# A two-layer streaming encoder on 8 cores: the memory tokens' second load and some orders moved, and the output stored in one whole-row transfer

## The chip, the cores and the metric

One Trainium2 chip, one program on its 8 cores. The metric is the device time in microseconds of the slowest core. A profile is one execution; it gives the span of each core (first to last instruction), and every time below is counted from the start of that core's span.

## What is computed

Everything is float32. Two layers work on 512 prompt tokens and 64 sample tokens of width 1024, with 256 memory tokens beside them:

```
for i in range(2):
    h = rmsnorm(x, pre_norm[i])
    mk, mv = split(rmsnorm(mem, mem_norm[i]) @ w_mem_kv[i])        # 256 memory tokens, 512 + 512 columns
    q, k, v, qm, z = split(h @ w_in)                               # one joint projection
    o = stick_breaking(q, k, v) if i == 0 else window_attention(q, k, v, bias, sinks)
    om = softmax(qm mk^T / sqrt(128)) mv                           # 4 heads
    x = x + rmsnorm((concat(o, om) * silu(z)) @ w_out[i], post_norm[i])
```

Layer 0 has 12 heads of stick-breaking attention (an exponential of suffix sums), layer 1 has 24 heads over a window of 128 tokens plus the own 64, with a learned bias and sinks. Besides x, the new keys and values of all three attentions are outputs.

## The kernel before

**Who does what.** Cores 0 to 6 are prompt cores: each owns 64 prompt tokens, and carries 192 tokens (its own and the two chunks before) through layer 0, because layer 1 looks back 128. Core 7 is the sample core: it owns the 64 sample tokens and the first prompt chunk, 128 in all. Both bodies are in one program (`emit` is called for each shape, and every engine branches on the core's kind).

**Weights as a stream.** The weights are a list of 128-column tiles of 512 KB. SyncE (SP) loads them in order into `w_in`, a ring of 6 slots on prompt cores. The loop over `w` waits, before it issues tile `w`, until TensorE (PE) is done with tile `w - 6` (`last_use`). On prompt cores the first 88 tiles are multiplied in a split form: ScalarE (ACT) rounds a tile to fp32r (`split_hi`, L1237, into `w_hi`), VectorE (DVE) or GpSimd (POOL) subtracts to get the remainder (`split_lo`, L1536 or L710, into `w_lo`, in place in the ring), and PE adds hi x hi, lo x hi and hi x lo. From tile 88 on (layer 1) the tiles are used raw, in pairs of 1 MB, `w1`.

**The order of each engine is written out by hand.** Each engine runs its list strictly in order and waits on semaphores, so a wait holds up all that stands behind it on that engine. The stages that the change touches:

- The start: ACT alternates `split_hi`, `round_x` (rounding of the tokens) and `square_x` (squares for the norm).
- The end of layer 0: PE works through the output projection, `out` 0 to 7, of two tiles each (T_OUT0 = 64 is the first; the tiles are sorted so that tiles 64 to 71 serve `out` 0 to 3 and then `out` m has tiles 64 + 2m and 65 + 2m). Behind every `out` m, ACT copies one half from PSUM (`y_copied`), DVE adds the other half (L1751), ACT squares (L1240), and then each engine runs what `hi_behind[m]` and `lo_behind[m]` list as splits of the tiles T_OUT0 + n. Tiles 80 to 87 are layer 1's memory keys and values.
- The memory tokens' second load (`mt`, 1 MB) is issued by SP at `mem_again`. ACT rounds it (`round_mem`, `mh_hi`, L1262) in two halves, behind `out` 4 and behind `out` 5; DVE makes the remainders (`mem_rest`, `mh_lo`, L1508) as `rest_behind` says. PE then projects the memory keys `mk` 0 of layer 1: all hi x hi, all lo x hi, and then hi x lo, which waits for each `mh_lo`.
- Layer 1: `layer1_order` gives one order for PE, ACT and DVE of projections (q1, z1), their transposes (q1t, z1t), the attention's steps (s, n, t, v) and the three steps of the sigmoid gate. Gate steps 1 and 2 of DVE hand to ACT, and step 3 (L1856) waits for ACT's last exponential.
- The end: DVE adds the normed output to `x_res` in two halves. ACT stores the first and SP the second (L578). On prompt cores each store writes 64 of 128 columns of `out_y`, runs of 256 bytes.

## Time and profile before

| | |
|---|---|
| time, median of 3 runs (lowest to highest) | 462.17 us (461.69 to 464.72) |
| time of the profiled execution | 462.77 us |
| span of its slowest core (core 4) | 461.2 us |
| span of the fastest core (core 7, the sample core) | 445.0 us |
| PE, DVE, ACT, POOL busy | 95%, 63%, 40%, 29% of the span |
| weights and other reads from HBM | 82.18 MB, 188 GB/s over the span |

The profiled execution took 1.6 us more than the span of its slowest core. It is 0.6 us above the median of the three runs. Busy shares are means over the span; the stages differ, and so do the cores.

### The profile page before, as it was taken

The numbers are of one execution on the slowest core, as the hardware profiler recorded it, in microseconds if no ns is written. First come the engines' busy times: TensorE is split into PE (matmuls) and PEld (weight loads), VectorE is DVE, ScalarE is ACT, GpSimd is POOL, SyncE is SP. The second block draws the span as 40 slices with busy tenths as digits, with TensorE's granted clock in tenths as the row PEclk, the third lists the DMA queues.
The fourth block names the chain that finished last, engine by engine and source line by source line (L and its number), as shares of the span: only waits on it lengthen the run. The fifth ranks groups of instructions, "written<-read, shape, count | busy, mean of one in ns | idle before, by whom it ended". The sixth has DMA issues, their size and how long they took to land.

```text
span 461.2 us, 8745 instructions; the slowest of 8 cores (445.0 to 461.2 us)
## 1 busy us (share of the span) xinstructions
PE 440.2 (95%) x3082; PEld 394.9 (86%) x3082; DVE 292.1 (63%) x514; ACT 186.8 (40%) x307; POOL 133.4 (29%) x60
## 2 busy tenths in 40 slices
PE   5989999999999999999999999999997999999993
PEld 3989999997999889999999999999996998665672
DVE  3888511344985778777788777788658751365523
ACT  4775312254142444544454543445565200034311
POOL 0000444497232833566433665330000000000000
PEclk9999999999999999999999999999997999999997
DMA  7997222477022632664433244354894899999921
GB/s 206 284 335 237 94 92 93 142 224 228 2 92 89 224 103 100 204 230 161 147 131 103 105 149 137 104 179 120 295 297 181 253 335 339 339 355 315 318 112 29
DMA packets 28556, 86.27 MB, mean 187 GB/s; under 512 B 5348, under 2 KB 8476, under 8 KB 28252
## 3 DMA queue, kind: packets, MB, share of 16 engines
q1 hardware_dynamic: 24692, 83.95, 55.5%
q10 hardware_dynamic: 3816, 1.70, 1.4%
q8 instruction: 27, 0.44, 0.4%
q14 instruction: 21, 0.17, 0.1%
HBM read 82.18 MB, written 4.64 MB: 188 GB/s over the span
## 4 chain that ended last, share of the span: by engine, by line
PE 73%; DVE 10%; DMA 7%; ACT 4%; issue 3%; SPq 1%; DVEq 0%; ACTq 0%
PE ps L729 72%; DMA w_in<-weights 7%; PE ps L732 2%; DVE prompt_sig L1640 1%; ACT prompt_w_hi L1237 1%; DVE prompt_w_lo L1536 1%; ACT prompt_prob L1455 1%; DVE prompt_carry L1717 1%; DVE prompt_sig L1641 1%; DVE prompt_sb_e L1700 1%; DVE prompt_sp_lo L1713 1%; SPq L587 1%; DVE prompt_bias L1824 1%; DVE prompt_yT L1496 1%; DVE prompt_mh_lo L1508 0%
## 5 line engine op out<-in xcount | busy, mean ns | idle before, releaser
L710 POOL TENSOR_TENSOR prompt_w_lo<-w_in,prompt_w_hi 128x1024 fp32r<-128x1024 f32 x56 | 133.2, 2406 | 178.3 <-ACT prompt_w_hi L1237 99.8
L729 PE MATMUL ps<-prompt_h,prompt_w_hi 128*128 128x384 f32 (+1 forms) x448 | 135.5, 376 | 0.0
L1237 ACT ACTIVATE prompt_w_hi<-w_in 128x1024 fp32r<-128x1024 f32 x87 | 90.0, 1051 | 54.3 <-DMA w_in<-weights 54.2
L729 PE MATMUL ps<-prompt_h,prompt_w_lo 128*128 128x192 f32 (+1 forms) x352 | 102.1, 290 | 0.0
L729 PEld LDWEIGHTS ps<-prompt_h,prompt_w_hi 128*128 128x128 f32 x448 | 83.3, 188 | 7.8
L729 PEld LDWEIGHTS ps<-prompt_h,prompt_w_lo 128*128 128x128 f32 x352 | 66.8, 190 | 4.6
L729 PE MATMUL ps<-prompt_w_hi,prompt_h 128*128 128x256 f32 x384 | 68.9, 281 | 0.7 <-DVE prompt_w_lo L1536 0.7
L729 PEld LDWEIGHTS ps<-prompt_w_hi,prompt_h 128*128 128x128 f32 x384 | 59.3, 188 | 1.3 <-issue 1.3
L729 PE MATMUL ps<-prompt_w_lo,prompt_h 128*128 128x256 f32 x192 | 54.1, 282 | 0.0
L1536 DVE TENSOR_TENSOR prompt_w_lo<-w_in,prompt_w_hi 128x1024 fp32r<-128x1024 f32 x31 | 38.2, 1247 | 11.1 <-ACT prompt_w_hi L1237 10.7
L729 PE MATMUL ps<-prompt_u,prompt_w_hi 128*128 128x384 f32 x128 | 37.1, 362 | 0.3 <-DVE prompt_w_lo L1536 0.3
L729 PEld LDWEIGHTS ps<-prompt_w_lo,prompt_h 128*128 128x128 f32 x192 | 36.1, 188 | 0.0
L729 PE MATMUL ps<-prompt_w,prompt_h 128*64 128x256 f32 (+4 forms) x320 | 35.7, 358 | 0.0
L729 PEld LDWEIGHTS ps<-prompt_w,prompt_h 128*64 128x64 f32 (+1 forms) x320 | 24.2, 142 | 10.1 <-issue 1.8
L729 PE MATMUL ps<-prompt_u,prompt_w_lo 128*128 128x192 f32 x128 | 32.1, 251 | 0.0
L1640 DVE TENSOR_SCALAR prompt_sig<-prompt_sig 128x192 f32<-128x192 f32 x12 | 27.1, 2262 | 6.2 <-ACT prompt_sig L1384 6.2
L1599 DVE TENSOR_SCALAR prompt_sb_v<-ps,prompt_token_rstd 128x256 f32<-128x256 f32 x24 | 11.1, 480 | 29.9 <-PE ps L729 25.0
L1381 ACT ACTIVATE prompt_sb_e<-ps 128x704 f32<-128x704 f32 x12 | 9.1, 761 | 48.6 <-PE ps L729 48.6
L729 PEld LDWEIGHTS ps<-prompt_u,prompt_w_hi 128*128 128x128 f32 x128 | 24.0, 188 | 0.6 <-issue 0.5
L729 PEld LDWEIGHTS ps<-prompt_u,prompt_w_lo 128*128 128x128 f32 x128 | 24.4, 191 | 0.0
L1455 ACT ACTIVATE prompt_prob<-prompt_prob,prompt_stat 128x192 f32<-128x192 f32 x12 | 5.3, 443 | 38.6 <-DVE prompt_stat L1883 38.6
L729 PE MATMUL ps<-prompt_mh_lo,prompt_w_hi 128*128 128x256 f32 x64 | 17.3, 314 | 3.4 <-DVE prompt_mh_lo L1508 3.4
(194 smaller groups left out, 702.3 us busy)
## 6 DMA issues: line engine op xcount, KB each, us to landing
w_in<-weights SPq DMA_DIRECT2D x87, 512.0 KB, 5.1
prompt_w<-weights SPq DMA_DIRECT2D x26, 1024.0 KB, 19.4
prompt_x_tok<-x SPq DMA_DIRECT2D x4, 512.0 KB, 12.3
bias_full<-bias_rows ACTq DMA_DIRECT2D x12, 96.0 KB
prompt_bias<-bias_full SPq DMA_DIRECT2D x1, 1152.0 KB, 21.7
mem_tok<-mem SPq DMA_DIRECT2D x2, 512.0 KB, 5.9
out_mk<-prompt_mem_kT SPq DMA_DIRECT2D x2, 512.0 KB, 14.0
out_mv<-prompt_mem_v SPq DMA_DIRECT2D x2, 512.0 KB, 14.1
```

Of the source, the lines that this page charges most:

```text
L587: sp.dma_start(x_tok[:, ks, :], a["x"][:, ks, 0:NK]).then_inc(S(f"x_in{q}"), 16)
L710: G.tensor_tensor(w_lo[:, s, :, :], w_in[:, s, :, :], w_hi[:, s, :, :].bitcast(F32), ALU.subtract).then_inc(S("w_lo_done"), 1)
L729: return nc.tensor.matmul(out, lhs, rhs, start=start, stop=True, skip_group_check=True)
L732: return nc.tensor.transpose(out, in_, ident[0:rows, 0:rows])
L1237: A(w_hi[:, w % RING, :, :], w_in[:, w % RING, :, :], ACT.Copy).then_inc(S("w_hi_done"), 1)
L1381: A(e[:, :], flat[:, 0:SB], ACT.Exp).then_inc(S("a_done"), 1)
L1455: A(prob1[:, c % 2, t, 0:KEYS], prob1[:, c % 2, t, 0:KEYS], ACT.Exp, bias=stat[:, s, 1, t:t + 1], accum_out=stat[:, s, 2, t:t + 1])
L1496: return V.scalar_tensor_tensor(out=dst[:, k, :], in0=src[:, k, :], scalar=gains[:, g, l, k:k + 1], in1=r, op0=ALU.mult, op1=ALU.mult)
L1536: V.tensor_tensor(w_lo[:, s, :, :], w_in[:, s, :, :], w_hi[:, s, :, :].bitcast(F32), ALU.subtract).then_inc(S("w_lo_done_v"), 1)
L1599: done(V.tensor_scalar(vtok[:, t, g * 2 * P:(g + 1) * 2 * P], ps[:, bank(name), 0:2 * P], rs_tok[:, t:t + 1], None, ALU.mult), name)
L1640: chain(V.tensor_scalar(sigma, sigma, 1.0, None, ALU.add))
L1641: chain(V.reciprocal(sigma, sigma))
```

## The change

Six edits, all in the prompt body but for the last and for the place of the wait in the second:

1. `mem_again` is T_OUT0 + 13 instead of T_OUT0 + 14.
2. The memory load is issued ahead of the wait for the ring slot of tile `mem_again`, not behind it. So the load stands right behind tile 76 in SP's queue and ahead of tile 77; it stood behind tile 77.
3. `hi_behind`: the split of tile 79 (T_OUT0 + 15) moves from behind `out` 4 to behind `out` 5.
4. `mem_rest`: two of the eight behind `out` 5, and six behind `out` 6 ahead of the split of tile 81, instead of four and four, each behind the splits. At the start ACT rounds tile 7 ahead of `square_x(0)`, and `square_x(1)` stands ahead of tile 8 instead of behind tile 9.
5. Gate step 3 of layer 1 is held back to the next round of the order, behind that round's evacuations.
6. DVE adds the output into a tile of its own, `y_out` (8 x 128 per partition, common to both bodies, over the bias), whose second half it zeroes on prompt cores. SP stores it in one transfer of 512 KB, 4 KB per partition, behind the branch. ACT stores nothing at the end.

```diff
-            self.mem_again = T_OUT0 + 14
+            self.mem_again = T_OUT0 + 13
-        self.hi_behind = ((9,), (10,), (11,), (12, 13), (14, 15), (16,), (17, 18), (19,))
+        self.hi_behind = ((9,), (10,), (11,), (12, 13), (14,), (15, 16), (17, 18), (19,))
-        self.rest_behind = {5: (0, 1, 2, 3), 6: (4, 5, 6, 7)}
...
         if not sh.past:
+            order.append(held)
             order += [("n", u) for u in scored if u != last]
...
-        order.append(gates[2])
+        if sh.past:
+            order.append(gates[2])
+        held = gates[2]
...
-    def store_out(eng, half):
-        ks = slice(half * KT // 2, (half + 1) * KT // 2)
-        eng.wait_ge(S("x_new"), 2 + half + 1)
-        eng.dma_start(a["out_y"][:, ks, 0:NO], x_res[:, ks, NQ - NO:NQ]).then_inc(S("y_stored"), 16)
+    def store_out(eng):
+        eng.wait_ge(S("x_new"), 4)
+        eng.dma_start(a["out_y"], y_out[:, :, :]).then_inc(S("y_stored"), 16)
...
+            if w == sh.mem_again:
+                if not sh.past:
+                    sp.wait_ge(S("o_ready"), SBH)
+                sp.dma_start(mt[:, :, :], a["mem"]).then_inc(S("mem_in"), 16)
             use = last_use(w - sh.ring)
             if use[0] == "half":
                 sp.wait_ge(S("half_used"), use[1] + 1)
             else:
                 projected(sp, use)
-            if w == sh.mem_again:
-                if not sh.past:
-                    sp.wait_ge(S("o_ready"), SBH)
-                sp.dma_start(mt[:, :, :], a["mem"]).then_inc(S("mem_in"), 16)
...
         round_x(1)
+        split_hi(7)
         square_x(0)
-        split_hi(7)
         round_x(2)
         round_x(3)
+        square_x(1)
         split_hi(T_V)
         split_hi(T_V + 1)
-        for q in range(1, 4):
+        for q in range(2, 4):
             square_x(q)
...
+            if m == 6:
+                mem_rest(1, range(2, KT))
             for w in sh.lo_behind[m]:
                 split_lo(T_OUT0 + w)
-            if m in sh.rest_behind:
-                mem_rest(1, sh.rest_behind[m])
+            if m == 5:
+                mem_rest(1, range(2))
...
+        if NO < 2 * CHUNK:
+            V.memset(y_out[:, :, NO:2 * CHUNK], 0.0)
...
-            V.tensor_tensor(res, res, y1[:, ks, :], ALU.add).then_inc(S("x_new"), 1)
+            V.tensor_tensor(y_out[:, ks, 0:NO], res, y1[:, ks, :], ALU.add).then_inc(S("x_new"), 1)
```

## Rows read from the trace of the kernel before

**Rows 1.** Spans and mean granted clock of five cores

```profile
core 0: 454.9 us, clock 0.996
core 1: 460.1 us, clock 0.988
core 2: 460.6 us, clock 0.986
...
core 4: 461.2 us, clock 0.986
...
core 6: 457.8 us, clock 0.990
```

**Rows 2.** PE timeline, cores 0, 2, 2, 4, 6: start, us, instruction, idle before

```profile
346.25 1.55 PE L729 MATMUL ps<-prompt_mh_lo,prompt_w_hi 128*128 128x256 f32 x4 [1.28 <-DVE prompt_mh_lo L1508]
...
341.24 0.41 PE L729 MATMUL ps<-prompt_u,prompt_w_hi 128*128 128x384 f32 x1 [1.44 <-DVE prompt_w_lo L1536]
...
350.44 1.55 PE L729 MATMUL ps<-prompt_mh_lo,prompt_w_hi 128*128 128x256 f32 x4 [2.00 <-DVE prompt_mh_lo L1508]
...
350.01 1.74 PE L729 MATMUL ps<-prompt_mh_lo,prompt_w_hi 128*128 128x256 f32 x4 [3.43 <-DVE prompt_mh_lo L1508]
...
347.85 1.15 PE L729 MATMUL ps<-prompt_mh_lo,prompt_w_hi 128*128 128x256 f32 x3 [1.02 <-DVE prompt_mh_lo L1508]
```

**Rows 3.** Stretch 344:358, cores 0, 2, 4: busy, clock, DMA share, GB/s

```profile
344.00:358.00 14.00, 12.61 (x99) 11.87 (x98) 12.27 (x24) 6.83 (x10) 0.00 (x0) 1.00 0.90 312
...
344.00:358.00 14.00, 11.89 (x78) 11.15 (x77) 11.83 (x22) 7.81 (x13) 0.00 (x0) 0.88 0.61 211
...
344.00:358.00 14.00, 10.57 (x64) 10.07 (x63) 11.76 (x22) 7.40 (x12) 0.00 (x0) 0.76 0.53 188
```

**Rows 4.** ACT timeline of core 4, and last the memory's wait on core 2

```profile
330.84 1.06 ACT L1237 ACTIVATE prompt_w_hi<-w_in 128x1024 fp32r<-128x1024 f32 x1 [0.28 <-DMA w_in<-weights]
...
332.85 0.36 ACT L1240 ACTIVATE prompt_y_sq<-prompt_yT 128x192 f32<-128x192 f32 x1 [0.74 <-DVE prompt_yT L1751]
...
335.22 1.71 ACT L1262 ACTIVATE prompt_mh_hi<-mem_tok,gains 128x256 fp32r<-128x256 f32 x4 [2.01 <-DMA mem_tok<-mem]
...
336.99 1.71 ACT L1262 ACTIVATE prompt_mh_hi<-mem_tok,gains 128x256 fp32r<-128x256 f32 x4 [2.45 <-DMA mem_tok<-mem]
```

**Rows 5.** DVE timeline of core 4: a split, four remainders

```profile
337.99 1.22 DVE L1536 TENSOR_TENSOR prompt_w_lo<-w_in,prompt_w_hi 128x1024 fp32r<-128x1024 f32 x1 [4.10 <-ACT prompt_w_hi L1237]
...
349.38 1.67 DVE L1508 SCALAR_TENSOR_TENSOR prompt_mh_lo<-mem_tok,gains,prompt_mh_hi 128x256 fp32r<-128x256 f32 x4
```

**Rows 6.** SP timeline of core 4: issues

```profile
320.50 5.20 SPq L582 DMA_DIRECT2D w_in<-weights  x4
327.75 0.33 SPq L636 DMA_DIRECT2D mem_tok<-mem  x1
```

**Rows 7.** Stretch 324:332 on cores 2 and 4, columns as before

```profile
324.00:332.00 8.00, 8.00 (x58) 8.00 (x57) 5.06 (x8) 4.49 (x8) 0.00 (x0) 1.00 0.90 262
...
324.00:332.00 8.00, 8.00 (x58) 8.00 (x57) 5.12 (x8) 5.28 (x9) 0.00 (x0) 1.00 0.88 291
```

**Rows 8.** Layer 1 on core 4: DVE gate step 3, PE behind it

```profile
415.56 0.42 DVE L1856 TENSOR_TENSOR prompt_silu<-ps,prompt_sig 128x256 f32<-128x256 f32 x1 [2.06 <-ACT prompt_sig L1442]
...
416.57 0.41 PE L732 MATMUL ps<-consts,prompt_z_tok 128*128 128x128 f32 x2 [0.51 <-DVE prompt_z_tok L1844]
```

**Rows 9.** PE timeline of core 1, start of the memory values

```profile
32.57 0.36 PE L729 MATMUL ps<-prompt_w_hi,prompt_mh_hi 128*128 128x256 f32 x1 [1.91 <-DVE prompt_w_lo L1536]
```

**Rows 10.** Output stores by SP, cores 4 and 7: KB, us to landing

```profile
out_y<-prompt_x_res SPq DMA_DIRECT2D x1, 128.0 KB, 4.3
...
out_y<-sample_x_res SPq DMA_DIRECT2D x1, 256.0 KB, 2.1
```

**Rows 11.** All loads by L582 on core 4, issue to landing

```profile
DMA to landing us min/median/max: 3.1/4.9/14.1
```

**Rows 12.** DVE on core 4 behind the last projection's first half

```profile
447.92 0.42 DVE L1911 COPY prompt_y_tok<-ps 128x256 f32<-128x256 f32 x1 [3.12 <-PE ps L729]
```

More of the change, by code:

```diff
@@ L207, in layer1_order @@
     turns = {i + 1: (x + "t", g) for i, (x, g) in enumerate(OWN) if x != "out1"}
-    order, scored, last = [], [], len(attention_units(sh)) - 1
+    order, scored, last, held = [], [], len(attention_units(sh)) - 1, None
     for i, x in enumerate(OWN[:-2]):
@@ L226, in layer1_order @@
             order.append(gates[1])
-        order.append(gates[2])
+        if sh.past:
+            order.append(gates[2])
+        held = gates[2]
+    assert sh.past or held is None
     order += [("v", u) for u, at in enumerate(sh.when["v"]) if at == len(OWN) - 2]
@@ L289, in _ @@
             both(eng, "sync")
-            eng.wait_ge(sems["y_stored"], 32)
+            bodies[0]["store_out"](eng)
+            eng.wait_ge(sems["y_stored"], 16)
         @block.gpsimd
@@ L340, in place @@
         assert at + 4 * math.prod(shape) <= nc.sbuf_top, name
-        if name in ("consts", "gains", "mem_tok", "w_in"):
+        if name in ("consts", "gains", "mem_tok", "w_in", "y_out"):
             if name not in common:
@@ L373, in emit @@
     ring_at = region(sh.ring * KT * P * 4)
+    y_out = place("y_out", [KT, 2 * CHUNK], v_at)
     key_mask = take("key_mask", [2 * KEYS])
@@ L1464, in scalar @@
         rstd(4, NO)
-        store_out(act, 0)
     def vector(dve):
@@ L1925, in vector @@
             res = x_res[:, ks, NQ - NO:NQ]
-            V.tensor_tensor(res, res, y1[:, ks, :], ALU.add).then_inc(S("x_new"), 1)
-    return {"first_loads": first_loads, "sync": sync, "gpsimd": gpsimd, "tensor": tensor, "scalar": scalar, "vector": vector}
+            V.tensor_tensor(y_out[:, ks, 0:NO], res, y1[:, ks, :], ALU.add).then_inc(S("x_new"), 1)
+    return {"first_loads": first_loads, "store_out": store_out, "sync": sync, "gpsimd": gpsimd, "tensor": tensor, "scalar": scalar, "vector": vector}
 OUT_SHAPES = {
```

1 line of the change is left out of this document (removed).

## The prediction

> **What bounds the kernel now.** I read the page's busy shares first: TensorE (PE) is busy 95% of the span of the slowest core, so a gain has to come from the few places where PE stands idle, from its clock, or from the tail. The spans come next [rows 1]: the sample core is 16 us ahead and plays no part, and the prompt cores, which do the same work, spread from 454.9 to 461.2 us. Asking the timeline of PE on each core for its idle time shows where they part: at the end of layer 0. PE waits there for the remainders `mh_lo` of the memory, 1.28 us on core 0, 2.00 on core 2, 3.43 on core 4, 1.02 on core 6, and on core 2 also 1.44 us for the remainder of tile 78 [rows 2]. The windows view of the 14 us around it adds the second loss [rows 3]: granted clock 1.00 on core 0, 0.88 on core 2, 0.76 on core 4. So core 2 loses 14 x 0.12 = 1.7 us and core 4 14 x 0.24 = 3.4 us to stretches at 1.2 instead of 2.4 GHz that begin behind the idle time. With the idle time that is up to 5.1 us on core 2 and 6.8 on core 4, and these are the two slowest cores. The rest of the path is matmuls that the change doesn't touch.
>
> The cause of the wait has two links. The memory lands late: ScalarE (ACT) stands 2.01 us for it on core 4 and 2.45 on core 2 before it can round it [rows 4]. And the order on VectorE (DVE) puts the last four remainders behind the split of tile 81, which waits for ACT again: they start at 349.38 on core 4 [rows 5], 14.2 us behind the first rounding.
>
> **The memory's load.** On core 4 SP issues tiles 74 to 77 from 320.50 to 325.70, the last of them at 325.4 if an issue takes 0.33 us, and the memory at 327.75 [rows 6]: one tile of PE's work, 2.3 us, lies between two issues. In its new place the load follows tile 76 at once and not tile 77 plus a wait: some 4.2 us earlier. What that buys is bounded by the DMA engines. Memory and tile 77 are the same 1.5 MB in either order, so whichever is second can't land earlier than the memory did, but for the idle DMA time that is filled. Between 324 and 332 us the engines' busy share was 0.90 on core 2 and 0.88 on core 4 [rows 7], which leaves 0.8 and 1.0 of the 8 us. So tile 77 is the one that is late now: on core 2 at 336.99 - 0.8 = 336.2, on core 4 at 335.22 - 1.0 = 334.2, where it had landed at 330.84 [rows 4]. Queued behind it on ACT are the split of tile 77, the copy of `out` 4, its square, and only then the rounding of the memory; from the split's start to the square's end is 330.84 to 333.21 [rows 4], 2.4 us, of which I take 2.2, as the sum that DVE was at in between will be done. The rounding then starts at R = 338.4 on core 2, 1.4 us later than before, and at 336.4 on core 4, 1.2 later. If the engines have more room, R can fall back to the memory's own landing, some 3 us earlier; with no room it is 2.2 later than before. Both ends are kept below.
>
> **The orders behind it.** From R on: four roundings 1.7, the split of tile 78 1.06, its remainder 1.22 [rows 4, 5], so PE gets tile 78 at R + 4.0. The split of tile 79 now stands behind the copy and the square of `out` 5, which cost ACT and DVE a round trip of some 1.3 us, and comes at R + 5.0; its remainder ends at R + 7.3. PE has 2.3 us of work between the two, so it idles about 1.0 us that it didn't idle before. Its next 2.3 us of matmuls end at R + 9.6 and the first memory key tile then needs the remainders from R + 11.4 to R + 12.1. DVE makes two of them behind tile 80 and six behind the add of `out` 6, 0.42 us each, without the wait for tile 81, and ends at R + 12.5. So the tile is done at R + 12.8. Before, its last matmuls kept pace with the last four remainders and ended at 350.44 + 1.55 = 352.0 on core 2 and at 350.01 + 1.74 = 351.8 on core 4 [rows 2], that is 15.0 and 16.5 us behind the first rounding. The new order is worth 2.2 us on core 2 and 3.7 on core 4, and the later R takes back 1.4 and 1.2. **Net: 0.8 us on core 2, 2.5 us on core 4.** What was one stretch of idle time becomes two or three of about 1 us each. Tile 81's remainder comes behind at R + 13.7 and PE needs it 1.8 us behind the first key tile, at R + 14.6: no wait, with 0.9 us to spare.
>
> **The clock.** It follows the idle time, but not its length alone: core 0 idled 1.28 us and kept 1.00, core 6 idled 1.02 us, yet its mean is 0.990 against 0.996 on core 0 [rows 1 to 3]. With about 1 us at several places I give each core an even chance of a low stretch, of 1.7 us as on core 2. On core 4 that is a gain of 1.7 us in any case, and of 3.4 if it stays up. The Trainium skill, TensorE: Matmul & The Clock Gate (What's actually happening), says that the gate follows how busy the engine has been lately and that its observation runs free, so that one kernel shows different numbers of slow matmuls from run to run. The trace agrees as far as it goes (cores 0 and 6); by that rule the 1.7 us come and go between executions, and the even chance is all that can be said.
>
> **Gate step 3 in layer 1.** On core 4 DVE stands 2.06 us for ACT before step 3, the next evacuation is queued behind it, and PE waits 0.51 us for that [rows 8]. With step 3 held back the evacuation goes ahead, inside the 2.06 us. Step 3 itself ends when it did, and the normalising behind it 0.5 us earlier. Gain 0.5 us on every prompt core; bounds 0 and 0.5. At the other three places PE doesn't wait for it.
>
> **The start.** On core 1 PE waits 1.91 us for the remainder of tile 7 [rows 9]. Without the square ahead of it (the shape of a split, 1.06 us [rows 4]) tile 7 comes about 1 us earlier. But a square now stands ahead of tile 8 and gives that us back wherever tile 8 has landed. I take 0.9 us on core 1, where PE lags most, 0.3 on core 2 and nothing on core 4; bounds: 1 us lost to 1 us won.
>
> **The output.** The last store, 128 KB in runs of 256 bytes, took 4.3 us from issue to landing on core 4; core 7 stored 256 KB in runs of 2 KB in 2.1 us [rows 10]. The new one moves 512 KB in runs of 4 KB. The nearest row of that size and shape is a weight tile with nothing ahead of it, 3.1 us, the shortest of all loads [rows 11]; it is a load, not a store, hence bounds of 2.1, core 7's, and of 4.9, the median of all loads. I take 3.1: 1.2 us won on core 4. On the other prompt cores I assume a quarter of that, 0.3 us: an estimate, as core 4's store is a single row taken on the slowest core. The zeroing of the second half has the size of a small copy (0.42 us) and lies in the 3.12 us in which DVE waits for PE [rows 12]; without that cover it would cost 0.4. The first half's store by ACT is not missed, as the end was set by the second. The Trainium skill, DMA: Bandwidth & Descriptors (Anatomy of one DMA), puts a transfer at some 2.0 us plus its bytes at 436 GB/s. By it this edit loses: 384 KB more are 0.9 us. The rows don't fit it: the rule gives 2.6 us for core 7's 256 KB (2.1 measured) and 2.3 for core 4's 128 KB (4.3 measured).
>
> **The sum.** It is made on the profiled execution, 462.77 us, that is 1.6 above its longest span and 0.6 above the median. Core 2: 460.6 - 0.8 (end of layer 0) - 0.5 (gate) - 0.3 (start) - 0.3 (store) = 458.7 us if its low clock stays, 457.0 without. Core 4: 461.2 - 2.5 - 1.7 - 0.5 - 1.2 = 455.3 with a low stretch of core 2's size, 453.6 without. Core 1: 460.1 - 0.5 - 0.9 - 0.3 = 458.4, less 1 to 3 for the end of layer 0. Core 6: 457.8 - 0.5 - 0.3 = 457.0, less up to 1.6. So the slowest span is 457.0 to 458.7, core 2's. With 1.6 for what lies around the span, and 0.6 off for what this execution lay above the median: 458.0 to 459.7. **Forecast: 458.8 us**, a gain of 3.4 us where idle time and clock of 5 to 7 us are at stake.
>
> **Rivals.**
> - **The stage opens.** The DMA engines have room, tile 77 lands before ACT wants it, no idle time is left at the end of layer 0, and the clock stays up everywhere. For it: ACT's 2 us of waiting for the memory would go, and each core's DMA engines were at 0.9, not 1.0, when the load was moved into that time. Against it: 0.8 to 1.0 us of room for a load that takes the engines over 3 us (1 MB at the 291 GB/s of core 4) [rows 7]. The last four matmuls also lose their pacing, 1.55 us for what takes 0.45. Core 2: 460.6 - 1.44 - 2.00 - 1.1 - 1.7 - 1.1 = 453.3, core 6: 457.8 - 1.0 of idle time - 0.7 of the same pacing - 1.7 of clock - 0.6 of gate and store = 453.8. Time 454.8.
> - **It doesn't do what it says.** The new waits of 1 us and the store's four times the bytes eat up what the orders give, and only the gate's 0.5 us is left: 461.7 us. For it: the net of 0.8 us on core 2 above is the difference of two larger numbers.
> - **Tile 77 behind 1 MB: slower.** No idle DMA time is filled, so on core 2 tile 77 lands at 337.0, R is 339.2, and PE gets tile 78 at 343.2 instead of 341.2. That is one idle stretch of 3.4 us, as long as core 4's, and I price it by core 4's clock loss, 3.4 us, while the low stretch of 1.7 behind the key tile stays. The key tile is done when it was. 460.6 + 3.4 - 1.1 = 462.9, time 463.9. It decides from where tile 77 lands over 4.5 us later than it did. Against it: the DMA engines were not full.
>
> **Chances.** Forecast 0.48 (its own range 457.2 to 460.6), the stage opens 0.28, nothing gained 0.14, slower 0.10. The range of 8 in 10 leaves out the slower case, the lower half of the opened stage and little else: 454.6 to 462.3. A difference under about 1%, 4.6 us, is what a measurement of this kernel can hardly tell from none. Faster than 457.55: the opened stage and a part of the forecast's own range, 0.34. Slower than 466.8: 0.04. Within: 0.62.
>
> **What would show it.** In the new profile ACT's split of tile 77 waits for DMA, where it waited 0.28 us, the rounding of the memory doesn't wait for DMA at all and starts 1 us later than before; PE's 2.0 to 3.4 us before L1508's remainders become under 0.5, with about 1 us each before tiles 78 and 79; PE's 0.51 us in layer 1 is gone; the store lands in about 3.1 us. The prediction is wrong if tile 77 lands early (the time nears 454.8), if the clock stays up with idle time left, or if the load's place moves other transfers so that PE waits for tiles 82 to 87.

## The result, and the profile after

The changed kernel takes **460.76 us**, median of 13 runs (459.0 to 487.81), against 462.17 for the kernel before, also 13. The ratio is **0.9964, 95% interval [0.9947, 0.998]**: 1.7 us faster (0.9 to 2.4; 1.4 by the two medians), where 3.4 were forecast. Runs in which one die's clock was disturbed are left out of this ratio and of every one below.

Spans of the profiled execution, the same cores as in [rows 1] and core 3, now the slowest:

```profile
core 0: 457.1 us, clock 0.990
core 1: 454.8 us, clock 0.994
core 2: 456.8 us, clock 0.995
core 3: 459.2 us, clock 0.996
core 4: 456.6 us, clock 0.994
...
core 6: 455.8 us, clock 0.994
```

The timeline of PE at the end of layer 0 shows where the idle time is now, first core 2, then core 4. The columns are those of [rows 2].

```profile
336.89 0.41 PE L732 MATMUL ps<-prompt_u,prompt_w_hi 128*128 128x384 f32 x1 [1.61 <-DVE prompt_w_lo L1539]
340.09 0.41 PE L732 MATMUL ps<-prompt_u,prompt_w_hi 128*128 128x384 f32 x1 [0.70 <-DVE prompt_w_lo L1539]
343.69 0.41 PE L732 MATMUL ps<-prompt_u,prompt_w_hi 128*128 128x384 f32 x1 [1.09 <-DVE prompt_w_lo L1539]
...
337.57 0.41 PE L732 MATMUL ps<-prompt_u,prompt_w_hi 128*128 128x384 f32 x1 [1.05 <-DVE prompt_w_lo L1539]
340.77 0.41 PE L732 MATMUL ps<-prompt_u,prompt_w_hi 128*128 128x384 f32 x1 [0.69 <-DVE prompt_w_lo L1539]
344.37 0.41 PE L732 MATMUL ps<-prompt_u,prompt_w_hi 128*128 128x384 f32 x1 [1.09 <-DVE prompt_w_lo L1539]
```

On cores 2 to 5 three waits for the remainder of a weight tile (77, 78, 79), on the other three cores two (78, 79), stand in the place of the one for `mh_lo`, which is gone on all cores. Over the stage, all of PE's waits from 312 to 372 us summed, the seven prompt cores idle 3.15 us on average, where it was 2.87. PE waits **longer** than before. What is won is in the clock and in the pace of a few matmuls, told below the table of stages. The stretch 344:358, cores 2 and 4 [rows 3]:

```profile
344.00:358.00 14.00, 14.00 (x115) 13.86 (x114) 13.35 (x27) 8.41 (x14) 0.00 (x0) 1.00 0.64 221
...
344.00:358.00 14.00, 13.63 (x109) 13.53 (x110) 13.35 (x26) 9.08 (x16) 0.00 (x0) 1.00 0.82 240
```

It is 1.00 on both, and over 340:360 on all seven, where it was 0.83 on core 4 (3.4 us lost), 1.00 on core 0 and 0.91 on the other five (1.7 us each) before: a mean loss of 1.7 us that is gone. But that is one execution of each kernel. Over 32 executions of the kernel before (those beside the first four experiments) the mean clock of the prompt cores was 0.9920, a loss of 3.65 us of their spans; the profiled one had 0.9897, a loss of 4.7. Over the 12 executions of the changed kernel it was 0.9939, a loss of 2.77. So the clock gave back some 0.9 us on average, half of what the two profiles show.

ACT's timeline, core 4 and then core 2, beside [rows 4]; DVE's remainders and SP's issues of core 4, beside [rows 5, 6]:

```profile
334.56 1.06 ACT L1240 ACTIVATE prompt_w_hi<-w_in 128x1024 fp32r<-128x1024 f32 x1 [4.54 <-DMA w_in<-weights]
335.52 0.31 ACT L1397 ACTIVATE prompt_yT<-ps 128x192 f32<-128x192 f32 x1
336.39 0.36 ACT L1243 ACTIVATE prompt_y_sq<-prompt_yT 128x192 f32<-128x192 f32 x1 [0.55 <-DVE prompt_yT L1754]
336.66 1.69 ACT L1265 ACTIVATE prompt_mh_hi<-mem_tok,gains 128x256 fp32r<-128x256 f32 x4
...
341.58 0.36 ACT L1243 ACTIVATE prompt_y_sq<-prompt_yT 128x192 f32<-128x192 f32 x1 [2.08 <-DVE prompt_yT L1754]
...
333.88 1.06 ACT L1240 ACTIVATE prompt_w_hi<-w_in 128x1024 fp32r<-128x1024 f32 x1 [6.35 <-DMA w_in<-weights]
...
335.98 1.69 ACT L1265 ACTIVATE prompt_mh_hi<-mem_tok,gains 128x256 fp32r<-128x256 f32 x4
```

```profile
346.94 2.46 DVE L1511 SCALAR_TENSOR_TENSOR prompt_mh_lo<-mem_tok,gains,prompt_mh_hi 128x256 fp32r<-128x256 f32 x6
```

```profile
320.26 2.91 SPq L586 DMA_DIRECT2D w_in<-weights  x3
323.26 0.38 SPq L635 DMA_DIRECT2D mem_tok<-mem  x1
325.13 9.50 SPq L586 DMA_DIRECT2D w_in<-weights  x5
```

The load leaves 4.5 us earlier (323.26, it was 327.75), tile 77 lands behind it, and ACT stands 4.54 and 6.35 us for that tile. Behind it the memory is there and is rounded without a wait. In the stretch 324:332 the DMA engines' share, 0.90 and 0.88 before [rows 7], is now (core 2, core 4):

```profile
324.00:332.00 8.00, 8.00 (x59) 8.00 (x58) 4.42 (x7) 2.84 (x5) 0.00 (x0) 1.00 0.96 278
...
324.00:332.00 8.00, 8.00 (x58) 8.00 (x57) 5.03 (x8) 4.34 (x7) 0.00 (x0) 1.00 1.01 277
```

Layer 1 on core 4: gate step 3 waits 1.39 us for ACT, the evacuation is ahead of it, and PE has no wait before its `z_tok` (it had 0.51, [rows 8]):

```profile
412.05 0.42 DVE L1861 TENSOR_TENSOR prompt_silu<-ps,prompt_sig 128x256 f32<-128x256 f32 x1 [1.39 <-ACT prompt_sig L1446]
```

```profile
412.62 0.41 PE L735 MATMUL ps<-consts,prompt_z_tok 128*128 128x128 f32 x2
```

The start on core 1: no wait of 0.3 us or more before the memory values, which was 1.91 [rows 9], but one before the first tokens' matmul:

```profile
37.00 0.35 PE L732 MATMUL ps<-prompt_w_hi,prompt_h 128*128 128x256 f32 x1 [0.43 <-DVE prompt_w_lo L1539]
```

The output stores, cores 4, 3 and 7 (KB, us to landing), and the loads' landing on core 4, beside [rows 10, 11]; then the zeroing and the copy of [rows 12]:

```profile
out_y<-y_out SPq DMA_DIRECT2D x1, 512.0 KB, 3.5
...
out_y<-y_out SPq DMA_DIRECT2D x1, 512.0 KB, 4.4
...
out_y<-y_out SPq DMA_DIRECT2D x1, 512.0 KB, 2.7
```

```profile
DMA to landing us min/median/max: 3.6/4.8/11.9
```

```profile
440.99 0.48 DVE L1913 MEMSET y_out<- 128x512 f32 x1
444.06 0.43 DVE L1918 COPY prompt_y_tok<-ps 128x256 f32<-128x256 f32 x1 [2.58 <-PE ps L732]
```

Cores 0 to 6 take 4.2, 3.8, 4.4, 4.4, 3.5, 5.0 and 4.7 us, 4.3 on average; before, SP's last store took 3.1 to 4.3, 3.5 on average.

**Stages, mean of the seven prompt cores.** Six marks in the timelines divide each span: ACT's `token_rstd`, the last head's exponential, the first copies from PSUM of a memory value tile, of `win_v` and of `y_tok`, and SP's issue of the last store. The two parts that the table leaves out took 8.23 and 8.75 us in both.

| us | before | after |
|---|---|---|
| start, to `token_rstd` | 48.65 | 48.12 |
| layer 0's heads | 262.02 | 262.08 |
| **end of layer 0**, last exponential to first memory value tile | 57.65 | 56.26 |
| layer 1, `win_v` to `y_tok` | 69.28 | 68.95 |
| issue of the last store to the end | 4.16 | 4.58 |
| mean span | 458.74 | 456.97 |

The end of layer 0 gives 1.39 us. 1.7 of clock less 0.28 of idle time would be 1.4 as well, but that sum leaves out two things. The eight matmuls of the remainders of one memory tile now run as one row, on core 4:

```profile
348.64 1.26 PE L732 MATMUL ps<-prompt_mh_lo,prompt_w_hi 128*128 128x256 f32 x8
```

Before, the last four of the eight took 1.55 to 1.74 us at DVE's pace [rows 2], which counts as busy and not as idle. From the start of the fifth to that of the eighth it was 1.19 us on average and is 0.43 now: 0.76 us won. And a part of the low clock lay in time in which PE waited or was paced, so it cost less than 1.7: from the end of these matmuls to the first memory value tile the cores took 17.91 us before and take 17.00. The expectations below call this mark "the copy of the first memory key tile", and the store's "DVE's last add"; the numbers are those of the marks as named here.

### The profile page after: what moved, and what is told of

Its sections match the earlier page's. It is cut to its first block, busy times and chain, and to the rows that moved or that the text cites. A ratio compares the mean times of both kernels' runs of the same rounds, so it can differ in the third digit from the quotient of the medians.

```text
span 459.2 us, 8744 instructions; the slowest of 8 cores (451.5 to 459.2 us)
## 1 busy us (share of the span) xinstructions
PE 438.4 (95%) x3082; PEld 392.6 (85%) x3082; DVE 289.8 (63%) x515; ACT 186.0 (41%) x307; POOL 134.3 (29%) x60
## 4 chain that ended last, share of the span: by engine, by line
PE 74%; DVE 10%; DMA 7%; issue 4%; ACT 4%; SPq 0%; DVEq 0%; ACTq 0%
PE ps L732 72%; DMA prompt_x_tok<-x 3%; DMA w_in<-weights 2%; PE ps L735 2%; DMA mem_tok<-mem 2%; DVE prompt_w_lo L1539 2%; ACT prompt_w_hi L1240 1%; DVE prompt_sig L1643 1%; DVE prompt_mh_lo L1511 1%; DVE prompt_carry L1720 1%; DVE prompt_sig L1644 1%; DVE prompt_sb_e L1703 1%; DVE prompt_sp_lo L1716 1%; DVE prompt_yT L1499 1%; ACT prompt_h L1279 0%
## 5 line engine op out<-in xcount | busy, mean ns | idle before, releaser
L732 PE MATMUL ps<-prompt_w_hi,prompt_mh_hi 128*128 128x256 f32 x64 | 18.3, 286 | 0.9 <-DVE prompt_w_lo L1539 0.9
```

Of the source, the lines that this page charges most:

```text
L732: return nc.tensor.matmul(out, lhs, rhs, start=start, stop=True, skip_group_check=True)
```

## The experiments

Each was timed beside the kernel before on its own chip; on the three chips of the experiments in this table that kernel's median was 461.83 to 462.58 us. "Mean span" is that of the prompt cores over all executions compared, against the kernel before; the other columns are from the profile: end of layer 0, PE's idle time in it, and cores with a clock of 1.00 over 340:360.

| kernel | ratio to before, interval | mean span | end of layer 0 | idle | at 1.00 |
|---|---|---|---|---|---|
| before | | | 57.65 | 2.87 | 1 of 7 |
| changed | 0.9964 [0.9947, 0.998] | | 56.26 | 3.15 | 7 |
| e_load | 1.0035 [1.0017, 1.0053] | +1.12 | 58.95 | 3.99 | 1 |
| e_orders | 0.9942 [0.9925, 0.9958] | -2.44 | 55.08 | 2.18 | 7 |
| e_store | 1.0002 [0.9992, 1.0013] | +0.15 | 56.30 | 2.43 | 6 |
| e_start | 1.0006 [0.9994, 1.0018] | +0.38 | 57.26 | 2.80 | 2 |
| e_back | 0.9931 [0.991, 0.9952] | -2.09 | 54.66 | 1.81 | 7 |
| e_rest | none | -3.2 (2 runs) | 54.21 | 1.39 | 7 |
| e_halves | 0.994 [0.9918, 0.9962] | -2.08 | 54.77 | 1.87 | 7 |
| e_early | 0.993 [0.9902, 0.9958] | -2.89 | 54.09 | 1.32 | 7 |
| e_best | 0.9924 [0.9901, 0.9946] | -3.82 | 54.05 | 1.63 | 7 |
| e_late | 0.9988 [0.9975, 1.0] | -0.37 | 57.86 | 3.70 | 2 |
| e_own | 0.997 [0.9956, 0.9984] | -1.14 | 56.49 | 3.33 | 7 |
| e_two | 0.9984 [0.9972, 0.9997] | -0.74 | 56.09 | 2.98 | 7 |

The code of the end of layer 0 is the same in the kernel before, e_store and e_start, and one profile of each gives 57.65, 56.30 and 57.26 us, mostly by the clock. So differences of up to some 1.3 us in that column say little by themselves; the mean span has a standard error of 0.1 to 0.25 us (0.5 for e_rest).

**e_load: the load's place alone.**

```diff
-            self.mem_again = T_OUT0 + 14
+            self.mem_again = T_OUT0 + 13     # and ahead of the slot's wait
```

> The kernel before with the new place of the memory load alone (edits 1 and 2); all orders, the gate and the store as before. Stage measured: from the last head's exponential (ACT, 128x704) to the copy of the first memory key tile (DVE), 57.6 us before and 56.3 in the changed kernel, mean of the seven prompt cores. Theory A (the orders give the gain, the place costs): tile 77 lands behind the memory, ACT's split of it waits 4 to 6 us for DMA, PE waits 1 to 1.6 us before tile 77 and about 1 us before tiles 78 and 79, and it still waits over 1 us for the remainders mh_lo, as these stand behind the splits of tiles 78, 79 and 81: stage 58 to 59.5 us, time 0 to 2 us longer than before. Rival B (the early landing of the memory gives the gain and the orders only follow): ACT no longer waits 2 to 2.5 us for the memory, the stage is 56.5 or less, time 1 us or more shorter than before.

PE on core 4, before tiles 77 and 78 and before the remainders:

```profile
336.41 0.41 PE L729 MATMUL ps<-prompt_u,prompt_w_hi 128*128 128x384 f32 x1 [0.62 <-DVE prompt_w_lo L1536]
339.61 0.41 PE L729 MATMUL ps<-prompt_u,prompt_w_hi 128*128 128x384 f32 x1 [0.69 <-DVE prompt_w_lo L1536]
...
348.80 1.74 PE L729 MATMUL ps<-prompt_mh_lo,prompt_w_hi 128*128 128x256 f32 x4 [2.00 <-DVE prompt_mh_lo L1508]
```

Waits of 0.5 to 1.5 us before tile 77 on six of seven cores, 0.69 before tile 78 on the same six, none before tile 79, and then still 2.0 us for `mh_lo` on all. 1.12 us longer. Theory A stands, but for the wait it named before tile 79. The early load by itself is a loss.

**e_orders: both new orders at the end of layer 0, the load where it was.**

```diff
-        self.hi_behind = (..., (12, 13), (14, 15), (16,), ...)
+        self.hi_behind = (..., (12, 13), (14,), (15, 16), ...)
+            if m == 6: mem_rest(1, range(2, KT))    # ahead of the splits
+            if m == 5: mem_rest(1, range(2))        # behind them
```

> The kernel before with the new orders at the end of layer 0 alone (split of tile 79 behind out 5, two remainders behind out 5 and six behind out 6 ahead of the split of tile 81); the memory load stays behind tile 77. Theory A: tile 77 is there in time (no wait of PE before it), the memory's rounding still waits about 2 us for DMA, but the last remainders don't stand behind tile 81: the wait for mh_lo falls under 1 us, the stage (last exponential to first memory key copy) comes to 55.5 to 56.3 us, at or under the 56.3 of the changed kernel, time 1 to 2 us shorter than before. Rival B: the orders are worth nothing without the early load, since the memory lands as late as before: stage 57 to 58, time within 0.5 us of before.

```profile
335.41 1.71 ACT L1261 ACTIVATE prompt_mh_hi<-mem_tok,gains 128x256 fp32r<-128x256 f32 x4 [2.47 <-DMA mem_tok<-mem]
```

That is core 1: ACT waits for the memory as long as it ever did, and still the remainders are there in time and the clock stays at 1.00 everywhere. The ratio is 0.9942, a larger gain than that of the whole change. In the profiles its idle time fell by 0.69 us and its clock's loss by 1.7, and the last remainders' matmuls are no longer paced; the stage is 2.57 shorter. Over all executions its clock's loss fell by 1.0 us (from 3.65 to 2.63) and its mean span by 2.44. Theory A.

**e_store: the common output tile and its one store alone.** The diff is the change's own.

> The kernel before with the common output tile and its one store of 512 KB alone. From DVE's last add to the end of the span it was 4.2 us before and 4.6 in the changed kernel, means of the seven prompt cores. Theory A (four times the bytes cost more than the shorter runs and the second transfer of 256-byte runs): 4.5 to 4.8 us, time 0.3 to 0.6 longer than before. Rival B, the prediction's own sizing: 3.1 us to landing, so 3.5 us to the end, time 0.7 shorter; the 4.6 of the changed kernel would then come from something else of the change.

4.36 us from issue to end, 0.2 more than before; the time is the same, and the 0.15 us of mean span lie within their error. Theory A's direction, under its size; 3.1 us to landing is refuted. Its end of layer 0 shows something else. The code there is that of the kernel before, the idle time nearly so (2.43 us, it was 2.87), and yet the clock stayed up on six cores. That is one execution: over all ten the mean clock was 0.9922, where the kernel before had 0.9920. Core 1, PE and then the stretch 340:360:

```profile
347.67 1.54 PE L729 MATMUL ps<-prompt_mh_lo,prompt_w_hi 128*128 128x256 f32 x4 [2.13 <-DVE prompt_mh_lo L1507]
```

```profile
340.00:360.00 20.00, 17.75 (x138) 17.02 (x138) 16.67 (x33) 9.85 (x17) 0.00 (x0) 1.00 0.88 292
```

**e_start: the start's order alone.** The diff is the change's own.

> The kernel before with the new order of the start alone (tile 7 rounded ahead of the first square, the second square ahead of tile 8). Measure: the copy by ACT of the tokens' factors (prompt_token_rstd), at 48.7 us of the span before and 48.1 in the changed kernel, means of seven prompt cores whose spread is 3 us in either. Theory A: worth 0 to 0.5 us where tile 7 was waited for and nothing elsewhere: mean 48.2 to 48.7, time within 0.5 us of before. Rival B: the square ahead of tile 8 gives back more than that: 49.2 or more.

`token_rstd` at 48.49 us, the mean span 0.38 longer. PE's wait before the memory values fell, from 0.81 us on average to 0.34, and the one before the first tokens' matmul rose, from 0.10 to 0.78 (core 4):

```profile
38.44 0.36 PE L729 MATMUL ps<-prompt_w_hi,prompt_h 128*128 128x256 f32 x1 [1.32 <-DVE prompt_w_lo L1537]
```

Over the profiles of all kernels in the table, `token_rstd` comes at 48.36 us in the seven kernels with the new order and at 47.93 in the seven without it. Theory A's numbers are met (48.2 to 48.7, and the time within 0.5 us of before), and B's 49.2 is not; but the gain that A allowed for is a small loss, in B's direction, which the mean span shows and the time can't tell from nothing.

**e_back: the changed kernel with the load back behind tile 77.** The diff undoes that of e_load.

> The changed kernel with the memory load back in its old place (behind tile 77); orders, gate and store as changed. The stage from the last head's exponential to the first memory key copy was 57.65 us before, 58.95 with the load's place alone, 55.1 with the orders alone and 56.3 with both. Theory A (the two are additive: orders -2.6, place +1.2): stage 55.1, no wait of PE before tile 77, layer 1 0.35 us shorter than before by the gate, time 458.3 to 459 us, 1.5 us under the changed kernel. Rival B (the changed kernel's other edits made the early load pay): stage 56.3 or more, time 460 or more.

54.66 us, 0.9931: the changed kernel less its load's place gives nearly twice the gain. The two edits add up, in either surrounding (1.3 us in the stage from before to e_load, 1.6 from e_back to the changed kernel; 1.1 and 0.9 by the mean spans). Theory A.

**e_rest: the order of the remainders alone.**

```diff
-        self.rest_behind = {5: (0, 1, 2, 3), 6: (4, 5, 6, 7)}
+            if m == 6: mem_rest(1, range(2, KT))
+            if m == 5: mem_rest(1, range(2))
```

> The kernel before with one of the two new orders alone: two remainders of the memory behind out 5 and six behind out 6 ahead of the split of tile 81; ACT's split of tile 79 stays behind out 4. Theory A (this order gives the gain, the other one only adds ACT's round trip of 2.08 us before tile 79): the waits for mh_lo (2.0 us on most cores) are gone, no wait of 1.09 us before tile 79, clock 1.00 between 340 and 360 us on all prompt cores, stage 54.0 to 55.1 us, time 457.5 to 459. Rival B (both orders are needed, as tile 79's remainder on DVE and the first remainders collide): mh_lo or w_lo still waited for over 1.5 us, stage 56 or more.

Only two of its executions can be compared, 457.91 and 460.58 us, so there is no ratio. The profile is clear: 54.21 us, no wait for `mh_lo`, none before tile 79 (0.42 to 1.30 us before tile 78 on five cores); on core 4 PE has no gap at all in 24 us:

```profile
334.00:358.00 24.00, 24.00 (x190) 23.87 (x189) 20.47 (x37) 14.69 (x25) 0.00 (x0) 1.00 1.00 326
```

Theory A: this one order is the gain, and tile 79's later split takes 0.9 us of it back. Two executions are few; e_hi and e_rg below bear it out.

**e_hi: the later split of tile 79 alone.** This kernel and e_rg, e_best2 and e_best3 ran on a fourth chip. The kernel before took 466.52 us there at a mean clock of 0.971, and the clock is below 1.00 in this stage in the profiles of all four kernels. So the four are compared with that kernel before and with each other only.

```diff
-        self.hi_behind = (..., (12, 13), (14, 15), (16,), ...)
+        self.hi_behind = (..., (12, 13), (14,), (15, 16), ...)
```

> The kernel before with the other of the two new orders alone: ACT splits tile 79 behind out 5 instead of behind out 4; the remainders of the memory are ordered as before. Stage from the last head's exponential to the copy of the first memory value tile: 57.65 us before, 55.08 with both orders, 54.21 with the remainders' order alone. Theory A (this order only costs: ACT stands 2.08 us for DVE's add of out 5 before it can split tile 79): PE waits some 1 us before tile 79 as well as over 1 us for mh_lo, stage 58.3 to 59, time 0.5 to 1.2 us longer than before. Rival B (what it costs before tile 79 only moves a wait that the remainders would bring anyway): stage 57.5 to 58, time as before.

Ratio 1.0012 [0.9992, 1.0032], mean span 1.07 us longer, stage 58.63. Waits of 1.03 to 1.09 before tile 79 on four cores, and 1.81 for `mh_lo` on all. Theory A by the mean span; the slowest core's time can't tell it from nothing.

**e_halves: the memory load in two of 512 KB, round tile 77.**

```diff
+                sp.dma_start(mt[:, 0:KT // 2, :], ...)
+            if w == sh.mem_again + 1:
+                sp.dma_start(mt[:, KT // 2:KT, :], ...)
```

> The changed kernel with the memory load cut in two of 512 KB: the first ahead of tile 77 as now, the second ahead of tile 78. ACT rounds the halves one by one in any case. Theory A (tile 77 is late because 1 MB stands ahead of it): tile 77 lands some 1.5 to 2 us earlier, ACT's wait for it (4 to 6 us) falls by as much, PE's wait before tile 77 (1.0 to 1.6 us on four cores) is gone, the waits of 0.7 and 1.09 us stay, stage 55.1 to 55.6 us, time 0.7 to 1.2 under the changed kernel. Rival B (the DMA engines are full in that time, whatever the order): the late one is then the second half or tile 78, stage 56.3, time as the changed kernel.

ACT's wait for tile 77 on core 2, 6.35 us in the changed kernel:

```profile
332.97 1.06 ACT L1242 ACTIVATE prompt_w_hi<-w_in 128x1024 fp32r<-128x1024 f32 x1 [3.19 <-DMA w_in<-weights]
```

No wait before tile 77 on any core, stage 54.77, 1.5 us under the changed kernel; the waits before tile 78 (on three cores) and tile 79 (1.09 us on six) stay. Theory A, by more than its size.

**e_early: the memory load three tiles earlier.**

```diff
-            self.mem_again = T_OUT0 + 13
+            self.mem_again = T_OUT0 + 10
```

> The changed kernel with the memory load three tiles earlier, ahead of tile 74 instead of tile 77: issued at some 316 us instead of 322. The DMA engines' share on core 2 was 0.72 and 0.52 in the two stretches of 4 us from 312 to 320, against 0.9 to 1.0 from 320 to 344. Theory A (the idle DMA time ahead of 320 takes the memory): ACT waits for no DMA of over 1 us, the rounding of the memory starts right behind out 4's square, near 331, PE waits nowhere over 1.1 us, stage 54 to 55, time 457.5 to 458.5. Rival B: tiles 74 to 77 then come late one after the other, each with a wait of PE of 1 us or more between 320 and 340: stage 57 or more, time over 461.

Issued at 317.56 on core 2, landed without holding up any tile that PE waited for: no wait over 0.94 us. Stage 54.09, 0.993. Theory A, though ACT waits 1.4 to 3.3 us for tile 74, right behind the memory, which costs PE nothing.

**e_own and e_two: the store.** e_own stores each core's own columns only, in one transfer, which SP issues inside each core's own body; e_two cuts the whole rows in two transfers.

```diff
-        eng.dma_start(a["out_y"], y_out[:, :, :])
+        eng.dma_start(a["out_y"][:, :, 0:NO], y_out[:, :, 0:NO])          # e_own
...
+        eng.dma_start(a["out_y"][:, ks, :], y_out[:, ks, :])              # e_two, ACT and SP
```

> The changed kernel, but the one store writes only the columns that each core owns: on prompt cores 256 KB in runs of 256 bytes from the common tile, one transfer. From DVE's last add to the end: 4.16 us before (two transfers of 128 KB, the first 0.4 us ahead), 4.6 with one of 512 KB in runs of 4 KB. Theory A (the bytes decide, on seven cores that store at the same time): 4.2 to 4.4 us, time 0.2 to 0.4 under the changed kernel. Rival B (one transfer instead of two on two queues costs it): 4.6 us or more. Rival C (short runs are slow, and 512 KB in long ones make up for it): 5 us or more.

> The changed kernel, but the whole rows go in two transfers of 256 KB in runs of 2 KB, the first half by ACT behind its own add, the second by SP. Theory A (the bytes decide, and half of them leave 0.4 us earlier): 4.2 to 4.5 us from the last add to the end, 0.1 to 0.4 under the one transfer's 4.6. Rival B (a fixed cost, paid once by either): 4.6, as the changed kernel. Rival C (runs of 4 KB are what made the one transfer bearable): 4.9 or more.

From issue to end 4.47 and 4.39 us. Core 4's rows, e_own and then e_two's SP:

```profile
out_y<-y_out SPq DMA_DIRECT2D x1, 256.0 KB, 4.4
```

```profile
out_y<-y_out SPq DMA_DIRECT2D x1, 256.0 KB, 2.5
```

256 KB land in 3.4 to 4.5 us in runs of 256 bytes and in 2.5 to 2.6 in runs of 2 KB, on all seven cores: bytes and shape both count, and neither theory A nor C alone holds. e_two doesn't test what it was meant to, as ACT, behind its branch, issued 0.6 us **after** SP; that second transfer, of the same size and shape, took 3.3 to 3.9 us to land and set the end. The five kernels with the one whole-row store take 4.36 to 4.76 us to the end, the eleven with two stores of own columns 4.09 to 4.28.

**e_late: a longer pause at another place, for the clock.** Both new orders, and the load one tile later than before.

```diff
-            self.mem_again = T_OUT0 + 14
+            self.mem_again = T_OUT0 + 15
```

> The kernel before with both new orders and the memory load one tile later than before (behind tile 78): a test of the clock. It should give one idle stretch of PE of some 2.5 to 3.3 us before tile 78 (0.3 to 0.9 us with the load one tile earlier, plus 2.3), beside the 1.09 before tile 79 and 0.7 before the last memory tile. So far: 35 prompt cores in five kernels, whose PE never idled over 1.61 us at once in the stage, all show clock 1.00 between 340 and 360 us, with up to 4.1 us of idle time in pieces; of cores with one stretch of 1.8 us or more the greater part shows 0.91 or 0.83. Theory A (the length of the longest stretch decides): clock 0.91 or lower on most prompt cores, stage 55.1 + 2.3 + 1.7 = 59 us, time 461.5 to 463. Rival B (it was the place, right ahead of the memory keys with their short matmuls, and not the length): clock 1.00 on most, stage 57.4, time 460 to 461.

PE before tile 78 on cores 1 and 5, and the stretch 340:360 of each:

```profile
341.41 0.41 PE L728 MATMUL ps<-prompt_u,prompt_w_hi 128*128 128x384 f32 x1 [2.70 <-DVE prompt_w_lo L1535]
...
343.03 0.66 PE L728 MATMUL ps<-prompt_u,prompt_w_hi 128*128 128x384 f32 x1 [2.74 <-DVE prompt_w_lo L1535]
```

```profile
340.00:360.00 20.00, 17.50 (x136) 17.19 (x137) 17.55 (x33) 11.75 (x20) 0.00 (x0) 1.00 0.86 256
...
340.00:360.00 20.00, 17.26 (x113) 17.05 (x113) 15.60 (x26) 12.86 (x22) 0.00 (x0) 0.83 0.75 231
```

Two pauses of the same length, one with its clock up and one at 0.83. Five of seven cores were low, so the place alone (rival B) isn't it, though the stage, 57.86 us, is nearer its 57.4 than theory A's 59. Length alone isn't it either, but it goes with it: of 33 prompt cores with one pause of 1.78 us or more in the stage, over all kernels of the table, 24 show a low clock behind it; of 65 without one, one does, though many idle 2 to 4 us in pieces. Over its eleven executions the cores lost 3.66 us to the clock, as much as the kernel before (3.65), where e_orders lost 2.63. The time, 461.45, is just under the 461.5 to 463 of theory A.

**e_best: the good parts together.**

```diff
+        mem_rest as in e_rest, load ahead of tile 74, gate step 3 held back
```

> A version put together from what the runs so far gave: the kernel before, with the order of the remainders (two behind out 5, six ahead of the split of tile 81), with the memory load ahead of tile 74, and with gate step 3 held back; tile 79's split stays behind out 4, the start and the two stores are as before. Means over the prompt cores so far: stage 54.2 us with the remainders' order alone and 54.1 with all of the change plus the early load; layer 1 68.93 with the gate, 69.28 without; add to end 4.15 with the two stores, 4.6 with the one. Theory A (these add up): stage 53.3 to 54.0, layer 1 68.9, end 4.15, time 456.3 to 457.5 us, a ratio of 0.987 to 0.990 to the kernel before. Rival B (with the memory in time, something else is the bound of the stage, tiles 82 to 87 or the last split): stage 54.1 or more, time 457.5 to 458.5, as the early load alone.

Ratio 0.9924, the lowest of all, but 458.78 us and not 457. The idle time at tiles 77 to 79 is gone, and a new wait stands 20 us later on three cores (core 1, PE; core 5's stretch 362:370 is at 0.79 likewise):

```profile
363.89 0.36 PE L731 MATMUL ps<-prompt_w_hi,prompt_mh_hi 128*128 128x256 f32 x1 [2.54 <-DVE prompt_w_lo L1538]
```

```profile
362.00:370.00 8.00, 6.11 (x38) 6.14 (x39) 4.21 (x8) 1.09 (x3) 0.00 (x0) 0.79 1.00 315
```

PE now reaches the last memory tiles before the chain of the layer's norm on DVE and ACT has let tile 87's split through. Rival B's mechanism.

**e_rg: the remainders' order and the gate only.**

> The kernel before with the order of the remainders and with gate step 3 held back, nothing else. Theory A: stage 54.2 to 54.6 us as with the order alone, layer 1 from the copy of win_v to the first copy of y_tok 68.95 instead of 69.29, from the store's issue to the end 4.15: mean span of the prompt cores 3.2 to 3.6 us under the kernel before, time 457.8 to 458.8, ratio 0.991 to 0.993. Rival B (the stage's gain of 3.4 us doesn't reach the time, as the cores lose it later): ratio 0.994 or more.

0.9925 [0.9906, 0.9944], 463.49 against 466.52, mean span 3.56 us shorter, stage 54.50. By the ratio, two small edits give as much as any combination. Theory A. On this chip the clock is low without a pause ahead of it, core 4:

```profile
352.00:372.00 20.00, 20.00 (x150) 20.00 (x150) 15.49 (x31) 6.33 (x9) 0.00 (x0) 0.81 0.94 310
```

**e_best2 and e_best3: e_best with tile 87 split ahead of the squares, load ahead of tile 74 or 76.**

```diff
         rstd(2, NQ)
+        split_hi(RING_TILES - 1)
...
         mem_keys_evac(1, 2)
+        split_lo(RING_TILES - 1)
         mem_keys_evac(1, 3)
```

> The version put together (remainders' order, memory load ahead of tile 74, gate step 3 held back), and in it ACT's split of tile 87 ahead of the squares of x_res, and DVE's remainder of tile 87 ahead of the evacuation of the last memory key tile. In the version without this PE waited 2.54, 2.38 and 2.53 us before the last memory value tiles on cores 1, 2 and 5, since ACT's split of tile 87 stood behind squares that wait 3.8 us for DVE, and DVE's remainder behind two evacuations; on cores 1 and 5 the clock then fell to 0.79 over 362 to 370 us. Theory A: that wait falls by 0.8 to 1.3 us (the rest is the chain of the layer's norm on DVE ahead of it), the clock stays up, stage 53.0 to 53.6, time 456.5 to 457.5, ratio 0.988 to 0.990. Rival B (tile 86, whose remainder stands behind the norm's chain, is what is waited for): the wait stays at 2.4 us or more, time as before this edit, 458 to 458.8.

> The same, with the memory load ahead of tile 76 instead of tile 74 (some 4.5 us later). Theory A (the earlier, the sooner PE runs into the norm's chain on DVE; the later, the nearer the wait before tiles 77 and 78): PE idles under 1 us at once everywhere in the stage, clock 1.00, stage 53.0 to 53.8, time 456.5 to 457.5. Rival B (ahead of tile 76 it already delays tile 77 as in the changed kernel): 0.5 to 1.5 us before tile 77, stage 54.5 or more, time 458 or more.

e_best2: the wait before the last tile is 0.75 us on core 1 and at most 1.14 on any, so its cause was named right; but the ratio is 0.9933 [0.9917, 0.9949], no better than e_rg's. Its mean span is better, 4.1 us under the kernel before where e_rg's is 3.6; the time lies 4.7 us above that mean, e_rg's 3.9, and why is open. e_best3: PE waits for tile 76, now the one behind the memory, 1.03 to 2.48 us on four cores, ratio 0.9955 [0.9938, 0.9972], rival B. What e_best2 loses against its expectation is open: on that chip the clock is below 1.00 in this stage in all kernels.

## Why the prediction was right in part and wrong in size

- **The chain behind the load: right, one link missed.** Measured from the last head's exponential, the rounding of the memory (R) was predicted at 27.2 us on core 2 and 25.9 on core 4, and came at 27.0 and 26.4. From R, tile 78 was predicted at 4.0 and tile 79 at 7.3 with 1.0 us of idle time; core 4 shows 4.1, 7.7 and 1.09. The last remainders' matmuls end at R + 13.2 (predicted 12.8). The net gain there was 0.5 us on core 2 (0.8 predicted) and 1.6 on core 4 (2.5). Not foreseen was PE's own wait before tile 77, 1.05 to 1.61 us on four cores: the prediction made tile 77 late for ACT and asked only what it does to tiles 78 and 79.
- **The load's place: a loss, as worked out.** 1.4 and 1.2 us were taken back for it; e_load and e_back show 0.9 to 1.6. The rivals that priced it otherwise fall: the stage didn't open, and one idle stretch of 3.4 us didn't form.
- **The clock: two errors that cancel.** It stayed up on all seven cores, where the prediction gave even chances. They were read off two cores with 1.28 and 1.02 us; the profiles of the table give one in 65 for cores without a pause of 1.78 us, and that one is core 6 of the kernel before. But the loss to be won back was read off one execution as well: 1.7 us on core 2 and on average, where all executions give 0.9. Half of 1.7 stood in the sum, 0.85, and came out by luck. Even so this is the largest single part of the 1.2 us by which the mean span fell. The Trainium skill, TensorE: Matmul & The Clock Gate (What's actually happening), says that the gate's observation runs free, so one kernel shows different numbers of slow matmuls. By that rule one pause is followed by a low clock and another of its length is not; the trace agrees: 2.70 and 2.74 us on two cores in one execution of e_late, clock 1.00 and 0.83.
- **The gate: right.** The wait of 0.51 is gone everywhere; layer 1 is 0.33 us shorter, 0.5 was forecast. No run changes the gate alone, but layer 1 takes 68.93 to 68.97 us in the seven kernels of the table that have it and 69.28 to 69.30 in the seven that don't, whatever else they change.
- **The start: wrong in sign.** 0.3 us of gain on core 2 in the sum and 0.9 on core 1; measured 0.4 of loss on average. The prediction named the mechanism, the square that gives the us back ahead of tile 8, and then took its better end.
- **The store: wrong in sign.** "I take 3.1: 1.2 us won on core 4", 0.3 on the others. It lands in 4.3 us on average and ends 0.2 (e_store) to 0.4 us (changed kernel) later than the two stores, though the time of e_store shows no loss. The row it was sized by was a load with nothing beside it; core 7, whose store leaves first, shows 2.7. And the 4.3 us that it was held against were those of the second of two stores. ACT's, of the same size and shape and issued 0.34 us ahead, landed in 2.4 on core 4 before:

```profile
out_y<-prompt_x_res ACTq DMA_DIRECT2D x1, 128.0 KB, 2.4
```

  The Trainium skill, DMA: Bandwidth & Descriptors (Anatomy of one DMA), fits 2.0 us plus the bytes at 436 GB/s to transfers that GpSimd issues, and SP issues this one. By it the store would take 3.2 us and lose 0.9 by the added bytes: the sign is right, the loss is under half of it, and the landing on the prompt cores is 1.1 us over it.
- **The sum: the step that failed.** It gave 457.0 to 458.7 for the slowest span and had core 2 as the slowest; it was core 3, at 459.2, which the sum didn't hold. It took the profile's two worst cores and removed their losses, and put the start and the store on the side of the gains. But which core is worst changes: in the 32 executions of the kernel before that ran beside the first four experiments, cores 2 and 4 were the slowest in 16, the five others in 16. The distance from the mean prompt span to the time stays (458.1 and 462.05 before, 457.0 and 460.76 changed), so the time moves as the mean core does. For the mean core the terms are: load +1.1, orders -2.4, gate -0.3, start +0.4, store +0.2, in sum -1.1 (the gate by its stage, the rest by the timed experiments); the changed kernel's own mean span is 1.2 below the kernel before's. The forecast of 3.4 was made of 0.6 for taking core 2's span in place of core 4's, 0.8 of order and place at the end of layer 0, 0.85 of clock, 0.5 of gate, 0.3 of start and 0.3 of store. Of its 2.3 us too much, the choice of cores is 0.6, the start 0.7, the store 0.5, the end of layer 0 with its clock 0.3 (1.3 measured) and the gate 0.2. That the time fell by 1.4 to 1.7 us and not by 1.1 to 1.2 lies within its interval.

## What to carry to other kernels

An early load isn't free where the DMA engines are full: find who stands behind it in the queue, and on each engine what stands behind that. Here the order of eight small instructions on VectorE was worth more than the whole gain, some 3.2 us of the mean span; the later split of tile 79 took about 1 us of it back and the load's place another. Where the slowest of many equal cores sets the time, work out the mean core, not the worst of one profile, and take what the clock costs from many executions.

## What the runs showed of the hardware

- The same wait before the memory's remainders, 1.8 to 3.4 us, is followed by a low clock in one execution and not in another. With the same code there it was five of five cores in the kernel before, five of six in e_start and one of four in e_store. Idle time in pieces of 0.4 to 1.6 us, up to 4.1 us in all, left the clock at 1.00 on all seven cores of the changed kernel.
- A store of 512 KB in runs of 4 KB lands in 2.7 us on core 7, whose store leaves first, and in 2.9 to 5.0 on the seven others (five profiles); whether their number makes the difference no run shows. On these seven 256 KB take 2.5 to 2.6 us in runs of 2 KB and 3.4 to 4.5 in runs of 256 bytes. A second transfer of 256 KB in runs of 2 KB, issued 0.6 us behind the first, takes 3.3 to 3.9.
